# Plain float32 expert blocks held twelve units deep, and the second norm's affine part on turned rows

## The diff under test

In the experts the weights and the inputs stay plain float32. The split buffers, both split operations, the float32r copies of inputs and hidden values and the adding of halves are gone; `product` makes one matmul of 144 columns for each 128x128 block, straight from the loaded unit. All twelve units of an expert have a buffer each, and a unit is loaded again once its product is done; ten are loaded after the last output product and two after the last norm. A product writes one of four PSUM banks. ScalarE applies Silu to PSUM and copies the down products out; VectorE multiplies up by gate. The second norm stores rows that are only normalised (`xn2`), in `h_rows` too. Its scale and shift are applied to turned rows: by eight ScalarE operations in each output tile, and for each expert's gathered rows by eight on ScalarE (`input_front`) and eight on VectorE (`input_back`). So two of four broadcast lines of `mod_lines` fall away. Between output tiles one more top round is made (three after the tile and one inside it, five after the last). In the last expert ScalarE's part of the final norm begins at unit 4 instead of 8, its rows being loaded into the freed units 0 to 4, and VectorE's part follows the hidden products in one run.

```diff
-SPLIT = 4
 UPE = 12
+BANKS = 4
...
-        split = sb("split", [P, SPLIT, 2, KC, UW], f32r, stack=moe)
+        more = sb("more", [P, UPE - RAW, KC, UW], stack=moe)
+        sb("unused", [P, 2 * KC * UW], stack=moe)
         sb("g2_kept", [P, 2 * D], stack=moe)
         x_l = sb("x_l", [CAP_L, D], stack=moe)
         x_c = sb("x_c", [CAP_C, D], stack=moe)
-        xt = sb("xt", [P, KC, 2, CAP], f32r, stack=moe)
-        gate_f = sb("gate_f", [P, 2, 2, CAP], stack=moe)
+        xt = sb("xt", [P, KC, CAP], stack=moe)
         gate_s = sb("gate_s", [P, 2, 2, CAP], stack=moe)
-        up_f = sb("up_f", [P, 2, CAP], stack=moe)
-        hid_f = sb("hid_f", [P, 2, 2, CAP], stack=moe)
-        hid = sb("hid", [P, KC, 2, CAP], f32r, stack=moe)
+        hid = sb("hid", [P, KC, CAP], stack=moe)
...
             load_residual(0)
             load_residual(1)
             sp.wait_ge(lines_kept, 1)
             sp.dma_start(mod_lines, mod_turned).then_inc(lines_stored, 16)
             sp.wait_ge(lines_stored, 16)
-            sp.dma_start(bc[:, 0, :, :].rearrange("p s d -> p (s d)"), mod_line[0:2 * D].partition_broadcast(P))\
+            sp.dma_start(g1[:, :, :].rearrange("p s d -> p (s d)"), mod_line[0:2 * D].partition_broadcast(P))\
               .then_inc(gate1_loaded, 16)
-            sp.dma_start(bc[:, 1:3, :, :].rearrange("p v s d -> p (v s d)"), mod_line[2 * D:6 * D].partition_broadcast(P))\
-              .then_inc(norm2_loaded, 16)
-            sp.dma_start(g2[:, :, :].rearrange("p s d -> p (s d)"), mod_line[6 * D:8 * D].partition_broadcast(P))\
+            sp.dma_start(g2[:, :, :].rearrange("p s d -> p (s d)"), mod_line[2 * D:4 * D].partition_broadcast(P))\
               .then_inc(gate2_loaded, 16)
             for s in range(2, NT):
                 load_residual(s)
+            sp.wait_ge(mix_done, NT)
             for j in range(UPE):
-                if j < RAW:
-                    sp.wait_ge(mix_done, NT)
-                else:
-                    sp.wait_ge(lo_done, j - RAW + 1)
+                if j == 10:
+                    sp.wait_ge(xn2_ready, NT)
                 load_expert(0, j)
             with sp.Fori(1, NE) as e:
                 for j in range(UPE):
-                    sp.wait_ge(lo_done, e * UPE + (j - RAW + 1))
+                    sp.wait_ge(unit_done, e * UPE + (j + 1 - UPE))
                     load_expert(e, j)
...
-                    act.activation(hn2[:, s % 2, :], x1[:, s % 2, :], ACT.Copy, scale=rstd[:, 1, s:s + 1])\
+                    act.activation(xn2[:, s % 2, :], x1[:, s % 2, :], ACT.Copy, scale=rstd[:, 1, s:s + 1])\
                        .then_inc(xn2_ready, 1)
                     if s + 2 < NT:
                         mixer_high(s + 2)
                     act.wait_ge(hn2_turned, s + 1)
                     if s >= 2:
                         act.wait_ge(logits_done, s - 1)
-                    for h in range(2):
-                        last_i = act.activation(hn2_t[:, s % 2, 4 * h:4 * h + 4, :],
-                                                ps[:, 4 + h, :].rearrange("p (k n) -> p k n", k=4), ACT.Copy)
+                    st = stream(TILES[s])
+                    for k in range(KC):
+                        last_i = act.activation(hn2_t[:, s % 2, k, :], ps[:, 4 + k // 4, (k % 4) * P:(k % 4 + 1) * P],
+                                                ACT.Identity, scale=scale_a[:, k, st:st + 1],
+                                                bias=mod[:, SHIFT2 + k, st:st + 1])
...
-            def split_high(e, j):
-                m = e * UPE + j
-                load_base = e * (16 * UPE // RAW)
...
+            def silu(e, k):
+
+                act.wait_ge(unit_done, e * UPE + (2 * k + 1))
+                if not (isinstance(e, int) and e == 0 and k < 2):
+                    act.wait_ge(up_read, e * 4 + (k - 1))
+                act.activation(gate_s[:, k % 2, :, :], ps[:, 2 * k % BANKS, 0:2 * CAP].rearrange("p (i n) -> p i n", i=2),
+                               ACT.Silu).then_inc(gate_read, 1)
+
+            def keep_down(e, k):
+
+                act.wait_ge(unit_done, e * UPE + (9 + k))
+                out = ps[:, k, 0:2 * CAP].rearrange("p (i n) -> p i n", i=2)
+                act.activation(down[:, 2 * k:2 * k + 2, :], out[:, :, 0:CAP_L], ACT.Copy)
+                act.activation(down_c[:, 2 * k:2 * k + 2, :], out[:, :, CAP_L:CAP], ACT.Copy).then_inc(down_read, 1)
+
+            def input_front(e):
+
                 act.wait_ge(x_turned, e + 1)
-                act.activation(xt[:, :, 0, CAP_L:CAP], ps[:, 0, 0:KC * CAP_C].rearrange("p (k n) -> p k n", k=KC),
-                               ACT.Copy).then_inc(xt_c_hi, 1)
-                for h in range(2):
-                    last_i = act.activation(xt[:, 4 * h:4 * h + 4, 0, 0:CAP_L],
-                                            ps[:, 6 + h, :].rearrange("p (k n) -> p k n", k=4), ACT.Copy)
-                last_i.then_inc(xt_hi, 1)
-
-            def expert(e, is_first, is_last):
+                for k in range(4):
+                    act.activation(xt[:, k, 0:CAP_L], ps[:, 6, k * P:(k + 1) * P], ACT.Identity,
+                                   scale=scale_a[:, k, 0:1], bias=mod[:, SHIFT2 + k, 0:1])
+                for k in range(4):
+                    last_i = act.activation(xt[:, k, CAP_L:CAP], ps[:, 5, k * CAP_C:(k + 1) * CAP_C], ACT.Identity,
+                                            scale=scale_a[:, k, 1:2], bias=mod[:, SHIFT2 + k, 1:2])
+                last_i.then_inc(xt_front, 1)
+
+            def expert(e, is_last):
...
-                if s < NT:
-                    dve.wait_ge(xn2_ready, s + 1)
-                    if s == 0:
-                        dve.wait_ge(norm2_loaded, 16)
-                    link(dve.tensor_tensor(hn2[:, s % 2, :], hn2[:, s % 2, :], bc[:, 1, stream(t), :], ALU.mult))
-                    dve.tensor_tensor(hn2[:, s % 2, :], hn2[:, s % 2, :], bc[:, 2, stream(t), :], ALU.add)\
-                       .then_inc(hn2_ready, 1)
                 if s + 2 < NT:
                     mixer_low(s + 2)
                 if s >= 1:
                     affinities(s - 1)
                 if s >= TILES_A:
-                    rounds(4 if s == NT - 1 else 2)
+                    rounds(5 if s == NT - 1 else 3)
...
-            def split_low(e, j):
-                dve.wait_ge(hi_done, e * UPE + (j + 1))
-                dve.tensor_tensor(split[:, j % SPLIT, 1, :, :], raw[:, slot(MOE0 + j), :, :],
...
+            def hidden(e, k):
+
+                dve.wait_ge(unit_done, e * UPE + (2 * k + 2))
+                dve.wait_ge(gate_read, e * 4 + (k + 1))
+                dve.tensor_tensor(hid[:, 2 * k:2 * k + 2, :],
+                                  ps[:, (2 * k + 1) % BANKS, 0:2 * CAP].rearrange("p (i n) -> p i n", i=2),
+                                  gate_s[:, k % 2, :, :], ALU.mult).then_inc(up_read, 1)
+
+            def input_back(e):
+
+                dve.wait_ge(x_turned, e + 1)
+                for k in range(4, KC):
+                    dve.tensor_scalar(xt[:, k, 0:CAP_L], ps[:, 7, (k - 4) * P:(k - 3) * P], scale_a[:, k, 0:1],
+                                      mod[:, SHIFT2 + k, 0:1], ALU.mult, ALU.add)
+                for k in range(4, KC):
+                    ins = dve.tensor_scalar(xt[:, k, CAP_L:CAP], ps[:, 4, k * CAP_C:(k + 1) * CAP_C], scale_a[:, k, 1:2],
+                                            mod[:, SHIFT2 + k, 1:2], ALU.mult, ALU.add)
+                ins.then_inc(xt_back, 1)
...
             def expert(e, is_first, is_last):
-                for j in range(UPE):
-                    if j == 1 and not is_last:
-                        gather_index(e + 1)
...
+                if not is_last:
+                    gather_index(e + 1)
+                if not is_first:
+                    scatter_index(e - 1)
+                    scale_rows(e - 1)
+                for k in range(4):
+                    hidden(e, k)
+                if not is_last:
+                    input_back(e + 1)
+                if not is_first:
+                    dve.wait_ge(scattered, e * 32)
...
             gather_index(0)
-            for j in range(LAG):
-                split_low(0, j)
             dve.wait_ge(parts_spread, 2)
             dve.tensor_copy(g_part[:, :], ps[:, 4, 0:NE]).then_inc(routed, 1)
             dve.tensor_scalar(i_part[:, :], ps[:, 4, NE:2 * NE], float(KC), chunk_no[:, 0:1], ALU.mult, ALU.add)\
                .then_inc(routed, 1)
             dve.tensor_copy(g2_part[:, :], ps[:, 5, 0:P]).then_inc(routed, 1)
-            input_c_low(0)
-            input_low(0)
+            input_back(0)
...
             def turn_input(e):
 
                 pe.wait_ge(gathered, e * 32 + 32)
-                if not (isinstance(e, int) and e == 0):
-                    pe.wait_ge(psum_read, e * UPE - 5)
-                    if not (isinstance(e, int) and e == 1):
-                        pe.wait_ge(out_scaled, e - 1)
```

(140 more changed lines are left out.)

65 lines of the change are left out of this document (18 added, 47 removed).

## The computation

```python
hn2 = _rmsnorm(x, p['g_norm_ffn']) * (1 + scale2) + shift2
x = x + gate2 * _ec_moe(hn2, p['w_router'], p['w_exp_gate'], p['w_exp_up'], p['w_exp_down'])

def _ec_moe(h, w_router, w_exp_gate, w_exp_up, w_exp_down):
    flat = h.reshape(N, D)
    aff = jax.nn.softmax(jnp.einsum('nd,de->ne', flat, w_router).astype(jnp.float32), axis=-1)
    cap = EC_FACTOR * N // N_EXPERTS
    g, idx = lax.top_k(aff.T, cap)
    xs = flat[idx]
    hid = jax.nn.silu(jnp.einsum('ecd,edf->ecf', xs, w_exp_gate)) * jnp.einsum('ecd,edf->ecf', xs, w_exp_up)
    out = jnp.einsum('ecf,efd->ecd', hid, w_exp_down) * g[..., None].astype(h.dtype)
    y = jnp.zeros((N, D), h.dtype).at[idx.reshape(-1)].add(out.reshape(-1, D))
    return y.reshape(B, L, D)
```

## Where the time went without the edit

| | |
|---|---|
| time, median of 3 runs | 1378.34 us (1376.80 to 1380.22) |
| profiled execution, time / span | 1382.71 us / 1380.9 us |
| TensorE matmul busy | 1233.6 us (89%), 8261 records |
| TensorE weight load busy | 1081.9 us (78%) |
| VectorE busy | 1096.2 us (79%) |
| ScalarE busy | 628.0 us (45%) |
| GpSimd busy | 263.8 us (19%) |
| HBM read / written | 267.29 MB / 23.63 MB |
| mean granted TensorE clock | 0.947 |

### One profiled run, no edit

The page is one execution under the profiler, slowest core; times in us unless marked ns, Lnnn a source line. Parts: engine busy times, 40 slices in busy tenths (PEclk is TensorE's granted clock), DMA queues, the critical chain, the costliest instruction groups (busy, mean ns, idle before and its releaser), DMA issues.

```text
span 1380.9 us, 21567 instructions
## 1 busy us (share of the span) xinstructions
PE 1233.6 (89%) x8261; PEld 1081.9 (78%) x8261; DVE 1096.2 (79%) x1458; ACT 628.0 (45%) x671; POOL 263.8 (19%) x229
## 2 busy tenths in 40 slices
PE   5899688999899810999999999999999999999993
PEld 1465345555688710999999999999999999999993
DVE  2458899897546997688888888888888888888886
ACT  4315335442442220555555555555555555555562
POOL 2124340310011102001211211220220121121144
PEclk9999898999999955899999999999999999999997
DMA  9822210213533343579988988988998898898885
GB/s 327 271 63 96 92 61 31 91 62 101 220 120 110 124 165 108 165 251 278 286 256 284 298 251 279 278 276 274 278 287 264 277 289 254 285 296 249 282 278 184
DMA packets 251893, 291.44 MB, mean 211 GB/s; under 512 B 5968, under 2 KB 239648, under 8 KB 251472
## 3 DMA queue, kind: packets, MB, share of 16 engines
q1 hardware_dynamic: 239736, 255.95, 56.9%
q0 software_dynamic: 10592, 30.19, 8.5%
q10 hardware_dynamic: 1528, 4.81, 0.9%
HBM read 267.29 MB, written 23.63 MB: 211 GB/s over the span
## 4 chain that ended last, share of the span: by engine, by line
PE 58%; DVE 1%; DMA 0%; POOL 0%; ACT 0%; issue 0%; POOLq 0%; ACTq 0%; DVEq 0%
PE ps L1471 40%; PE ps L1473 15%; PE ps L1429 1%; PE ps L1442 1%; PE ps L1431 1%; DMA x_c<-h_rows,gi_ctx 0%; DVE split L1129 0%; POOL out_dram L790 0%; PE ps L1448 0%; DVE o_l L1202 0%; DVE xt L1172 0%; DVE o_c L1194 0%; DVE x_l L1259 0%; ACT junk L639 0%; DVE raw L1232 0%
## 5 line engine op out<-in xcount | busy, mean ns | idle before, releaser
L1471 PE MATMUL ps<-xt,split 128*128 128x288 f32 x2048 | 510.8, 344 | 2.8 <-DVE xt L1172 2.8
L1473 PE MATMUL ps<-xt,split 128*128 128x144 f32 x2048 | 472.1, 231 | 0.0
L1129 DVE TENSOR_TENSOR split<-raw,split 128x2048 fp32r<-128x2048 f32 x192 | 438.0, 2282 | 0.0
L577 ACT ACTIVATE split<-raw 128x2048 fp32r<-128x2048 f32 x192 | 367.1, 1913 | 148.3 <-PE ps L1473 148.3
L1473 PEld LDWEIGHTS ps<-xt,split 128*128 128x128 f32 x2048 | 394.7, 193 | 0.0
L1471 PEld LDWEIGHTS ps<-xt,split 128*128 128x128 f32 x2048 | 387.6, 189 | 2.8 <-issue 2.8
L1471 PE MATMUL ps<-hid,split 128*128 128x288 f32 x1024 | 254.8, 343 | 1.2 <-DVE hid L1134 1.2
L1473 PE MATMUL ps<-hid,split 128*128 128x144 f32 x1024 | 235.5, 230 | 0.0
L1329 PE MATMUL ps<-h_t,raw 128*128 128x384 f32 x576 | 197.4, 505 | 22.0 <-ACT r_a L508 19.8
L1473 PEld LDWEIGHTS ps<-hid,split 128*128 128x128 f32 x1024 | 196.4, 192 | 0.0
L1329 PEld LDWEIGHTS ps<-h_t,raw 128*128 128x128 f32 x576 | 112.8, 198 | 104.3 <-ACT r_a L508 24.4
(11 more groups left out here) (262 smaller groups left out, 1314.0 us busy)
## 6 DMA issues: line engine op xcount, KB each, us to landing
raw<-in_w_exp_gate_dram SPq DMA_DIRECT2D x64, 1024.0 KB, 5.1
raw<-in_w_exp_up_dram SPq DMA_DIRECT2D x64, 1024.0 KB, 5.1
raw<-in_w_exp_down_dram SPq DMA_DIRECT2D x64, 1024.0 KB, 5.7
raw<-in_w_mod_dram SPq DMA_DIRECT2D x24, 1024.0 KB, 11.4
raw<-in_w_in_dram SPq DMA_DIRECT2D x6, 1024.0 KB, 7.1
y_rows<-x POOLq DMA_DIRECT2D x9, 512.0 KB, 5.1
h_rows<-hn POOLq DMA_DIRECT2D x9, 512.0 KB, 3.0
raw<-y_rows SPq DMA_DIRECT2D x9, 512.0 KB, 4.8
```

Source lines behind the costliest of these rows:

```text
L577: act.activation(split[:, j % SPLIT, 0, :, :], raw[:, slot(MOE0 + j), :, :], ACT.Copy).then_inc(hi_done, 1)
L1129: dve.tensor_tensor(split[:, j % SPLIT, 1, :, :], raw[:, slot(MOE0 + j), :, :], split[:, j % SPLIT, 0, :, :].bitcast(f32), ALU.subtract).t ...
L1471: pe.matmul(out[:, 0:2 * CAP], split[:, j % SPLIT, 0, c, i * P:(i + 1) * P], src[:, c, :, :].rearrange("p h n -> p (h n)"), start=(c == 0) ...
L1473: ins = pe.matmul(out[:, 0:CAP], split[:, j % SPLIT, 1, c, i * P:(i + 1) * P], src[:, c, 0, :], start=False, stop=(c == KC - 1))
```

## Measured

About level: a run takes 0.46% more time than it did.

| | before | changed |
|---|---|---|
| time, median of 8 runs each | 1379.11 us (1376.80 to 1381.95) | 1385.90 us (1382.96 to 1388.88) |
| ratio, 95% interval | | 1.0046 (1.0030 to 1.0063) |
| profiled execution, time / span | 1382.71 / 1380.9 us | 1382.96 / 1381.2 us |
| TensorE busy | 1233.6 us | 1241.8 us |
| VectorE busy | 1096.2 us | 495.0 us |

The account below looks back on a forecast made before the run. TensorE's matmul records were taken to bound the experts, with the gain lying ahead of them. The terms 3 + 10.8 + 6.4 + 2 + 1 - 6 gave 17 us, so 1378.3 - 17 = 1361 us, range 1342 to 1390.

Parts of the forecast that it names:

- The term for the given-back time: Output tiles: eight ScalarE operations at about 0.25 us replace two, TensorE waits 1 us longer in eight tiles, 6 us lost.
- The added rounds: Tail after the last output tile: five top rounds of 2.15 us each leave it, a gain of 10.8 us.
- The gain ahead of the experts: Before the experts: top rounds, GpSimd's pause, the first gather and the last tile's passes together save 20.2 us.
- a shorter pause: Before the first gather: without VectorE's splits GpSimd's 6.48 us pause goes, so the gather starts some 6.4 us earlier.
- an earlier gather: First gather: starts some 6.4 us earlier and meets fewer weight loads, which saves an estimated 2 us more.
- two passes less: Last output tile: two VectorE passes of 1.23 us go, mostly filled by rounds, a gain of 1 us.
- TensorE's bound in the experts: Experts: TensorE's records, not VectorE's and ScalarE's split work, set the time; 121 ns a record, gain counted as 3 us.
- The rival of 130 ns a record: Experts: weight load and 144 columns overlap badly, adding 51 us, to about 1415 us; slower had chance 0.15.

## Looking back

### Why the prediction was wrong

A gain of 17 us, to 1361 us, was forecast; the kernel lost 6.8 us, from 1379.1 to 1385.9 us. **The main cause is the wait that the turned-row scaling puts into each output tile, and the low clock behind it.** The eight ScalarE operations that apply scale and shift to the turned rows take 2.90 us where two copies took 1.09; TensorE has 1.4 us of output product to do meanwhile, and then stands idle 1.6 us ahead of the router product; after that the granted clock falls to 0.50 for some microseconds. The eight periods from the first to the ninth residual grew from 112.4 to 141.3 us. With three more of the eight chunks of the second half of the output product (three matmuls each) placed behind the transposes, and nothing else changed, they took 112.1 us and the kernel 1357.96 us, ratio 0.9824 (0.9798 to 0.9850) to the kernel before.

- **The term for the given-back time failed.** It put 6 us on the longer ScalarE work: eight operations at 0.25 us each, one more microsecond of wait in eight tiles, where 28.9 us were measured. The 0.25 us came from no row; the operations took 0.36 us each (2.90 / 8), which makes the wait 1.6 us rather than 1, and a tile some 1.8 us longer. The larger miss is that the wait was counted by itself. Filling it with matmuls that nobody reads left the router product where it was and brought the stretch from 141.3 to 127.2 us: 14.1 us of the loss are the half clock after the wait, for which the sum had nothing. The other 15.1 us of the 29.2 between 141.3 and 112.1 us are the wait in seven of the eight periods, 13.0 us, and 2.1 us of one more top round in one of them. The Trainium skill's page "TensorE: Matmul & The Clock Gate", Part 1, says that the low rate is the default and that activity releases it, with two levels, 1.2 and 2.4 GHz; these traces agree on the two levels, with 0.50 and 1.00, and with 0.43 us from one output matmul to the next against 0.23. On the release they agree but for one run, with half the columns in the experts, in which the clock stayed at 0.50 for 96 us with TensorE busy throughout.
- **The added rounds were rightly a gain, and one place of them a cost.** With the top rounds between output tiles put back to their number before the change, one fewer a tile, and the rest of the change kept, the kernel took 1393.3 us, ratio 1.0090 (1.0061 to 1.0119), 0.44% above the changed kernel's. In the tile ahead of the sixth residual the third round holds the residual up by 2.1 us, for which the sum had nothing. It does so only beside the wait: with the wait hidden this period took 16.27 us with three rounds, against 16.26 before the change with two.
- **The gain ahead of the experts was right, its exact size partly by luck.** 20.2 us were forecast from fewer rounds, a shorter pause, an earlier gather and two passes less; from the ninth residual to the first expert product 78.0 us became 57.7, 20.3 less. Its parts miss to either side and cancel: up to GpSimd's pause ahead of the first gather 11.2 us (about four rounds of 2.15 us and the two passes of 1.23, instead of five rounds and 1 us, 11.8), from the pause to the gathered rows 9.0 us (14.7 became 5.7, against 8.4 forecast). The pause itself went from 6.48 to 0.18 us, with no VectorE split beside it; no run put the splits back alone.
- **TensorE's bound in the experts was right.** VectorE's work there fell from 676 to 101 us and ScalarE's from 431 to 103 us, and the loop only from 800.6 to 794.7 us, since TensorE is busy throughout in both. That is 5.9 us where 3 were put; 1.6 us of it are idle time of TensorE that went (2.1 us before, 0.6 after). Plain float32 makes two records of each matmul at two cycles a column, and 144 columns took 120.3 ns, where 121 had been put. The Trainium skill's page "FP8 and Floating Point Precision", "TensorE Precision Notes", counts four passes for true float32; two records of two cycles a column, 343 ns for 384 columns at a clock near 0.94, agree with that. The rival of 130 ns a record, by a bad overlap of weight load and columns, didn't come. With 72 instead of 144 columns in seven of eight expert matmuls the short records took 109 ns, so the floor lies some 10 ns under the 120.
- **The end wasn't in the sum.** The prediction had TensorE never idle from 558 us to the end, but it works only 2 us of the last stretch, behind the last turning of rows, in both kernels. That stretch grew from 22.6 to 25.6 us. In the changed kernel's order the last two row tiles of the final norm, which wait for ScalarE's squares, stand ahead of the last expert's scaling. The timeline of the changed kernel:

```profile
1355.62 1.09 PE L1366 MATMUL ps<-ident,down 128*128 128x128 f32 x8 [0.56 <-ACT down_c L579]
...
1359.68 1.28 DVE L1164 SCALAR_TENSOR_TENSOR raw<-raw,rstd,g_fin 128x1024 f32<-128x1024 f32 x1 [0.78 <-POOL rstd L645]
...
1361.24 1.40 DVE L1136 SCALAR_TENSOR_TENSOR o_c<-ps,g_ctx,h_t 16x512 f32<-16x512 f32 x2
```

The last expert's rows are turned by 1357.6 us, and VectorE scales them from 1361.24 us on; before, turned by 1360.3 us, they were scaled from 1360.36 us. This is read from the traces; no run moved those norms alone.

With the scale and shift back on rows the kernel took 1366.2 us, ratio 0.9899 (0.9869 to 0.9928): all the rest of the change together is a gain of 1.0%. With the turned-row scaling kept and its wait hidden, as above, the whole change is a gain of 1.8%.

### What to carry to other kernels

When work moves from one engine to another between two steps of TensorE, compare its length with what TensorE has left to do in between; if it is longer, the wait comes once in every tile, and here, at a wait of 1.6 us, the low clock behind it cost as much again (14.1 beside 13.0 us). Reordering what TensorE does anyway, so that enough of it stands behind the hand-over, brought all of that stage's loss back (141.3 to 112.1 us) without touching the longer work. Taking 576 us of VectorE's and 328 us of ScalarE's work out of the experts, beside a TensorE that is never idle, bought 0.7% of that stage (800.6 to 794.7 us): look for the gain where the bound engine stands still, which was the stretch of top rounds and first gather (20.3 us).

### What was not expected of the hardware

- After a wait of 1.6 us and the router product of 1.96 us behind it the granted clock fell to 0.50, in each of seven tiles, and it stayed there for 3 to 4 us in five of them and nearly 7 in two. In the kernel before, the same router products without the wait left it at 1.00 in these tiles; only the ninth, where TensorE has no output product left to do, ran at 0.50 there too.
- With 72 columns in place of 144 the experts began at a clock of 0.50 and stayed there for 96 us with TensorE busy throughout; with 144 columns it was at 0.53 in the loop's first 3.2 us and at 1.00 from 564.5 us on. This is one run; why the clock rose at 658 us and not earlier is open.
- GpSimd's addition of 128 single values took 6.48 us beside three VectorE subtractions of 128x2048 float32 (537.07 to 543.74 us; the addition ended at 543.81), and 0.18 us without them in the changed kernel. The kernel before makes 33 more such additions from 557.8 us on, while VectorE goes on subtracting in the experts: half of them took under 0.2 us, the longest 2.2; in the changed kernel all 34 took 0.18 to 0.21 us.
